# The modulation of a decoder layer: one part between projection tiles, none in the sample attention, five page slots

### What does this kernel compute?

```python
mod = einsum('bd,de->be', silu(c), w_ada) + b_ada        # w_ada: 2048 x 12288, six parts of 2048
shift1, scale1, gate1, shift2, scale2, gate2 = split(mod, 6)
h = rmsnorm(x) * (1 + scale1) + shift1
q_nsa, kv_nsa, g_nsa, q_dil, kv_dil, g_merge = project(h, w_in)
# prompt: compressed, selected, window and dilated attention
# sample: the same against caches; the selected pages of each sample lie in a paged pool (page_table)
x = x + gate1 * (merge(o_nsa, o_dil) @ w_out)
x = x + gate2 * swiglu(rmsnorm(x) * (1 + scale2) + shift2)
y = rmsnorm(x)
```

### What was edited?

One part more is computed before the prompt attention: the fourth, in 8 steps behind projection tiles 5, 9, 13 and so on to 33. Its weights go through the one buffer that lies over `x`. The prompt attention holds parts 5 and 6 whole (16 steps, units 0 to 16), and the sample attention holds none. The buffer over `x` becomes the fifth page slot from the start of the sample attention on; the slots of pages and dilated rows are dealt out anew.

```diff
--- before.py
+++ after.py
@@ -342,8 +342,8 @@
     kcS, vcS = (at(CMP0 + n * B * P, B * P).rearrange("p (b n) -> p b n", n=P) for n in range(2))
     Ed, PTd = S[0][:, 0:408], PTs[0][:, 0:6 * P]
     oRd = [at(KSB[2], 1024).rearrange("p (b f) -> p b f", f=P), at(KSB[0], P)]
-    SLOT_OF = [0, 3, 1, 2] * 2 + [0, 3, 4, 1, 2, 0, 3, 4]
-    USE_BEFORE = {8: 4, 9: 5, 11: 6, 12: 7, 13: 8, 14: 9, 15: 10}
+    SLOT_OF = [0, 4, 1, 2, 3, 0, 4, 1, 2, 3, 0, 1, 4, 2, 3, 0]
+    USE_BEFORE = {5: 0, 6: 1, 7: 2, 8: 3, 9: 4, 10: 5, 11: 7, 12: 6, 13: 8, 14: 9, 15: 10}
 
     def g_slot(w):
 
@@ -391,8 +391,8 @@
     ADA_PARTS, ADA_K = 6, 2
     ADA_STEPS = KT // ADA_K
     NA = ADA_PARTS * ADA_STEPS
-    ADA_FIRST, ADA_LAST, ADA_NORM = 3, 3, 2
-    NA1, NA2, NA3 = ADA_FIRST * ADA_STEPS, ADA_LAST * ADA_STEPS, NA - 4
+    ADA_FIRST, ADA_LAST, ADA_NORM = 3, 4, 2
+    NA1, NA2 = ADA_FIRST * ADA_STEPS, ADA_LAST * ADA_STEPS
     X_OF_STEP = [a * 5 // 4 for a in range(NA1)]
     ROW_AT = {X_OF_STEP[(p + 1) * ADA_STEPS - 1] + 1: p for p in range(ADA_FIRST)}
     NORM_AT = X_OF_STEP[ADA_NORM * ADA_STEPS - 1] + 1
@@ -402,7 +402,7 @@
 
     def ada_slot(a):
 
-        return a % 3 if a < NA1 else 3 if a < NA2 or a >= NA3 else (a - NA2 + 3) % 4
+        return a % 3 if a < NA1 else 3 if a < NA2 else (a - NA2 + 3) % 4
 
     def ada_block(a):
         at_ = (ring0, ring0 + SLOT, ring0 + 2 * SLOT, xT0)[ada_slot(a)]
@@ -410,7 +410,7 @@
 
     def ada_banks(part_):
 
-        return (bank[3], bank[1]) if part_ < ADA_FIRST else (bank[1], bank[1]) if part_ < ADA_LAST else (bank[6], bank[7]) if part_ < ADA_PARTS - 1 else (bank[6], bank[6])
+        return (bank[3], bank[1]) if part_ < ADA_FIRST else (bank[1], bank[1]) if part_ < ADA_LAST else (bank[6], bank[7])
     merge_high, wout_high = ffn_high[0:3], ffn_high[3:] + ffn_high[0:3]
     late = region + (KT + 4) * T
     x_high = tiles_at((late + 7 * T, 8), (late + 19 * T, 5), (spare + 4096, 3), (late, 7), (late + 15 * T, 4), (spare + 4096 + 3 * T, 1))
@@ -439,7 +439,7 @@
     x_ts = mem[:, region + 4 * D:region + 5 * D]
     vec_rows = mem[:, region + 5 * D:region + 5 * D + 2 * P].rearrange("p (u f) -> p u f", u=2)
     assert region + 5 * D + 512 <= fourth
-    rows_of_tiles = {ADA_PARTS - 1: last_row}
+    rows_of_tiles = {p: mem[:, tmV0:tmV0 + 512] for p in range(ADA_FIRST, ADA_LAST)}
 
     def ada_row(part_):
 
@@ -544,11 +544,11 @@
     UNITS = [("d", qt, h) for h in range(HG) for qt in range(QT)] + [("n", qt, g) for g in range(G) for qt in range(QT)]
     ND = HG * QT
     NU = len(UNITS)
-    NF = NA3 - NA2
+    NF = NA - NA2
     UNIT_OF_STEP = {NA2 + i: i * 9 // 8 for i in range(NF)}
-    PART_END = {UNIT_OF_STEP[(p + 1) * ADA_STEPS - 1]: p for p in range(ADA_LAST, ADA_PARTS - 1)}
+    PART_END = {UNIT_OF_STEP[(p + 1) * ADA_STEPS - 1]: p for p in range(ADA_LAST, ADA_PARTS)}
     TURN_AT = {10: ADA_LAST, 21: ADA_LAST + 1}
-    assert max(PART_END) < 17 and 2 * (NA - NA3) == B
+    assert max(PART_END) < 17
 
     third_e = mem[:, CONST["dilmask"][0]:CONST["dilmask"][0] + EW]
 
@@ -600,7 +600,7 @@
 
         for c, (col, n) in enumerate(CHUNKS):
             if c < 4:
-                sp.wait_ge(*pe_.at("ada", NA1 - 3 if c < 2 else NA1 - 2))
+                sp.wait_ge(*pe_.at("ada", max(a for a in range(NA1) if ada_slot(a) == c // 2)))
             else:
                 sp.wait_ge(*pe_.at("acc", c - 4))
             sp.dma_start(chunk_piece(chunk_low(c), c, F32), rows(w_in, slice(col, col + n))).then_inc(*proj_in[c % 4].mark("proj", c, by=16))
@@ -620,7 +620,7 @@
         for a in range(NA2 + 1, NA2 + 4):
             sp.wait_ge(*pe_.at("acc", NT - 2 if a == NA2 + 1 else NT - 1))
             ada_load(a)
-        for a in range(NA2 + 4, NA3 + 1):
+        for a in range(NA2 + 4, NA):
             sp.wait_ge(*pe_.at("ada", a - 4))
             ada_load(a)
             if a == NA2 + 13:
@@ -631,7 +631,7 @@
         def dil_load(w):
 
             kv, q = (w - 8) // 4, w % 4
-            sp.wait_ge(*(pe_.at("used", USE_BEFORE[w]) if w in USE_BEFORE else pe_.at("ada", NA - 1)))
+            sp.wait_ge(*pe_.at("used", USE_BEFORE[w]))
             for b in (2 * q, 2 * q + 1):
                 for g, (_, d) in enumerate(DIL):
                     src = i_[f"cache_dil{g + 1}_kv"][0, b].rearrange("(n r) s h d -> n r s (h d)", r=d)[:, 0, kv]
@@ -644,9 +644,6 @@
             if b >= 4:
                 sp.wait_ge(*pe_.at("win_used", b - 4))
             sp.dma_start(win_v[b % 4], rows_of_window[:, :, 1, :]).then_inc(*win_v_in[b % 4].mark("use", b, by=16))
-            if b and b % 2 == 0:
-                sp.wait_ge(*pe_.at("ada", NA3 + b // 2 - 1))
-                ada_load(NA3 + b // 2)
         for w in (8, 9, 10, 13, 11, 12, 14, 15):
             dil_load(w)
 
@@ -658,9 +655,9 @@
                     sp.dma_start(slot(2)[kv * DH:(kv + 1) * DH, 0:8, :], head_rows(kv, slice(0, CW))).then_inc(w_ld["merge"][2], 16)
                 sp.dma_start(slot(2)[:, 8:12, :], rows(w_bd, slice(0, CW))).then_inc(w_ld["merge"][2], 16)
         for s in range(3):
-            sp.wait_ge(*pe_.at("used", (11, 12, 14)[s]))
+            sp.wait_ge(*pe_.at("used", (11, 13, 14)[s]))
             merge_load(s, (C_MERGE, C_MERGE + D, 0)[s])
-        sp.wait_ge(*pe_.at("used", 15))
+        sp.wait_ge(*pe_.at("used", 12))
         sp.dma_start(x_all, x_kept).then_inc(x_back, 16)
         with sp.Fori(1, 8) as i:
             cols = [sp.snap(i * CW + C_MERGE), sp.snap(i * CW + (C_MERGE + D))]
@@ -729,10 +726,10 @@
             for w in range(B):
                 if w == 0:
                     pool.wait_ge(*dve_.at("sample_q"))
-                elif w < 4:
-                    pool.wait_ge(*pe_.at("ada", NA3 - (1, 3, 2)[w - 1]))
+                elif w < 5:
+                    pool.wait_ge(*pe_.at("ada", NA - 5 + w))
                 else:
-                    pool.wait_ge(*pe_.at("used", w - 4))
+                    pool.wait_ge(*pe_.at("used", USE_BEFORE[w]))
                 src = i_["cache_sel_kv"][0].rearrange("n (j t) s h d -> (n j) (t s h d)", j=8)
                 pool.indirect_dma_start(at(g_slot(w), SLOT), None, src, bass.IndirectOffsetOnAxis(runs[:, w:w + 1], 0))\
                     .then_inc(*slot_pages[SLOT_OF[w]].mark("use", w, by=16))
@@ -1181,11 +1178,9 @@
                     dil_scores(z - 1)
         pe.wait_ge(*act_.at("o", NU - 1))
         pe.wait_ge(*dve_.at("max", NU - 1))
-        pe.wait_ge(*dve_.at("mod", ADA_PARTS - 2))
+        pe.wait_ge(*dve_.at("mod", ADA_PARTS - 1))
         for b in range(B):
             turn_keys(b)
-            if b % 2:
-                ada(NA3 + b // 2)
             if b % 2 == 0 and b:
                 pair_probs(b // 2 - 1)
             key_scores(b)
@@ -1193,7 +1188,6 @@
                 pair_values(b // 2 - 1)
         dil_steps(0, 6)
         pair_probs(3)
-        ada_turn(ADA_PARTS - 1)
         dil_steps(6, 9)
         pe.wait_ge(*dve_.at("pt", "s", 3))
         turn(bank[2][0:8, 0:P], stat_m.rearrange("p c r -> p (c r)"), ident)
@@ -1218,7 +1212,6 @@
             last = mm(out, vcS[0:NBS, b, :], ptc[0:NBS, b * H:(b + 1) * H], start=False, stop=True)
         last.then_inc(*pe_.mark("oT"))
         pe.wait_ge(*dve_.at("dp"))
-        pe.wait_ge(*dve_.at("mod", ADA_PARTS - 1))
         for g in range(NG):
             last = turn(bank[6][:, g * P:(g + 1) * P], Ed[:, g * P:(g + 1) * P], ident)
         last.then_inc(*pe_.mark("dpt", 0))
@@ -1423,7 +1416,7 @@
         cp(peb[0:64, :], bank[1][0:64, 0:2]).then_inc(*act_.mark("peb"))
         def weights_high(n):
             if n < 2:
-                act.wait_ge(*pe_.at("ada", NA1 - 1))
+                act.wait_ge(*pe_.at("ada", max(a for a in range(NA1) if ada_slot(a) == 2)))
             act.wait_ge(*proj_in[n % 4].at("proj", n))
             if n >= 2:
                 act.wait_ge(*pe_.at("acc", n - 2))
@@ -1672,8 +1665,6 @@
                 probs_copy(b // 2 - 1)
                 values_copy(b // 2 - 1)
         for z in range(0, NG * B, 2):
-            if z == 2:
-                ada_out(ADA_PARTS - 1)
             if z == 4:
                 exponentials(3)
             if z == 6:
@@ -2239,7 +2230,6 @@
         for z in range(1, NG * B, 2):
             if z == 7:
                 probs_copy(3)
-                ada_mod(ADA_PARTS - 1)
             if z == 9:
                 dve.wait_ge(*pe_.at("stats"))
                 link(v.tensor_reduce(st_m[0:8, :], bank[2][0:8, 0:P].rearrange("p (g c) -> p c g", g=4), AX.X, ALU.max))
```

### What did one profiled run look like?

How to read it: one execution, slowest core, us unless ns; L and a number is a source line. 1 busy time by engine, 2 the same in 40 slices (tenths; PEclk the granted TensorE clock), 3 DMA queues, 4 the chain that set the end, 5 groups by cost and what they waited for, 6 DMA issues and landing times.

```text
span 1916.7 us, 35711 instructions
## 1 busy us (share of the span) xinstructions
PE 1847.8 (96%) x15367; PEld 1699.5 (89%) x15367; DVE 972.4 (51%) x1620; ACT 750.2 (39%) x1102; POOL 59.2 (3%) x110
## 2 busy tenths in 40 slices
PE   7998999999999889999999989999999999999997
PEld 4555999999954657999999989999999999999996
DVE  3336556664368434544447674444444444745454
ACT  3336434344345433533334353333333333633332
POOL 0000000000000000000000000000000000000000
PEclk9999999999999898999999999999999999999998
DMA  9999667767699699978788767777778887788871
GB/s 389 404 424 366 218 181 194 184 179 190 211 423 401 226 374 300 311 219 273 219 273 286 264 215 272 272 271 263 263 263 269 271 272 240 239 291 269 288 270 45
DMA packets 343844, 516.66 MB, mean 270 GB/s; under 512 B 9041, under 2 KB 318713, under 8 KB 326953
## 3 DMA queue, kind: packets, MB, share of 16 engines
q1 hardware_dynamic: 323746, 371.69, 58.5%
q0 software_dynamic: 5248, 125.73, 16.6%
q10 hardware_dynamic: 14752, 17.83, 3.5%
HBM read 506.32 MB, written 101.07 MB: 317 GB/s over the span
## 4 chain that ended last, share of the span: by engine, by line
PE 89%; DMA 6%; DVE 4%; ACT 1%; issue 1%; SPq 0%; DVEq 0%; ACTq 0%
PE bank L1265 19%; PE bank L1266 19%; PE bank L1267 19%; PE bank L932 5%; PE bank L933 5%; PE bank L934 5%; DMA piece<-in_w_ada 4%; PE bank L823 3%; PE bank L860 2%; DMA mem<-in_cache_sel_kv,runs 1%; PE bank L849 1%; PE bank L1089 1%; PE bank L1160 1%; PE bank L982 1%; PE bank L790 1%
## 5 line engine op out<-in xcount | busy, mean ns | idle before, releaser
L1265 PE MATMUL bank<-piece,piece 128*128 128x264 f32 x3040 | 863.9, 284 | 0.9 <-DVE piece L2283 0.9
L1266 PE MATMUL bank<-piece,piece 128*128 128x264 f32 x3040 | 864.6, 284 | 0.0
L1267 PE MATMUL bank<-piece,piece 128*128 128x264 f32 x3040 | 863.1, 284 | 0.0
L2283 DVE TENSOR_TENSOR piece<-piece,piece 128x2048 fp32r<-128x2048 f32 (+2 forms) x216 | 440.8, 2053 | 471.6 <-ACT piece L1701 471.6
L1701 ACT CAST piece<-piece 128x2048 fp32r<-128x2048 f32 (+2 forms) x216 | 369.1, 1716 | 540.2 <-PE bank L1267 492.7
L1265 PEld LDWEIGHTS bank<-piece,piece 128*128 128x128 f32 x3040 | 572.2, 188 | 1.8 <-DVE piece L2283 1.6
L1267 PEld LDWEIGHTS bank<-piece,piece 128*128 128x128 f32 x3040 | 572.4, 188 | 0.0
L1266 PEld LDWEIGHTS bank<-piece,piece 128*128 128x128 f32 x3040 | 571.7, 188 | 0.0
L932 PE MATMUL bank<-piece,piece 128*128 128x264 f32 (+1 forms) x816 | 234.8, 288 | 0.0
L933 PE MATMUL bank<-piece,piece 128*128 128x264 f32 (+1 forms) x816 | 232.2, 285 | 0.0
L934 PE MATMUL bank<-piece,piece 128*128 128x264 f32 (+1 forms) x816 | 231.6, 284 | 0.0
(11 more groups left out here) (352 smaller groups left out, 1310.3 us busy)
## 6 DMA issues: line engine op xcount, KB each, us to landing
piece<-in_w_ada SPq DMA_DIRECT2D x48, 2048.0 KB, 14.0
out_s_dil<-in_cache_dil_kv POOLq DMA_DIRECT2D x64, 1023.5 KB, 6.4
piece<-in_w_in SPq DMA_DIRECT2D x50, 1024.0 KB, 5.7
piece<-in_w_gate SPq DMA_DIRECT2D x22, 2048.0 KB, 9.8
piece<-in_w_up SPq DMA_DIRECT2D x22, 2048.0 KB, 8.4
piece<-in_w_down SPq DMA_DIRECT2D x32, 1408.0 KB, 7.7
piece<-in_w_in SPq DMA_DIRECT2D x16, 2048.0 KB, 9.0
piece<-in_w_out SPq DMA_DIRECT2D x8, 2048.0 KB, 8.5
```

Of the source, the lines that this page charges most:

```text
L1265: mm(out, w_high[:, k, :], half_tile(x_high[k]), start=(start and k == first_tile), stop=False)
L1266: mm(out, w_high[:, k, :], half_tile(x_low[k]), start=False, stop=False)
L1267: last = mm(out, w_low[:, k, :], half_tile(x_high[k]), start=False, stop=(stop and k == len(x_high) - 1))
L2283: v.tensor_tensor(half_chunk(a, k_tiles, f, CW), raw, half_chunk(buffer, k_tiles).bitcast(F32), ALU.subtract)\
```

### What were the times without the change?

| | us |
|---|---|
| median of 3 runs | 1916.89 |
| lowest, highest run | 1913.49, 1920.48 |
| span of the profiled execution | 1916.7 |
| TensorE (PE) busy | 1847.8 (96%) |
| VectorE (DVE) busy | 972.4 (51%) |
| ScalarE (ACT) busy | 750.2 (39%) |

### What was expected?

It took TensorE to bound the projection and the sample attention's end to hang on TensorE's order. 16 - 7.4 - 6.0 - 0.6 - 5 = -3 us, plus a possible 1 us from the clock, gave 1913 us, range 1904 to 1922.

### Faster or slower?

New time over old: 1.0117, so slower.

The changed kernel takes 1938.74 us (median of 4 runs, 1936.62 to 1940.73) against 1916.39 us for the kernel before, now also a median of 4 runs: the ratio is 1.0117, 95% interval 1.0101 to 1.0134, so it is 22 us slower. The profiled execution spans 1936.8 us, 20.1 us more than before.

What follows compares the result with a forecast made beforehand.

Steps and rivals of the forecast that it cites:

- The projection: Between projection tiles, TensorE pays eight added steps in full, 8 x 1.85 = 14.8 us; with transposes, 16 us added.
- The sample attention: Four steps leave, 7.4 us back; TensorE's two page waits go, 6.0 us; the sixth part's transposes go, about 0.6 us.
- The prompt attention: Four steps leave, at most 7.4 us back; as they partly filled TensorE's gaps, 5 us was counted.
- their wait for weights: Early modulation steps keep their pace under full DMA, so TensorE's wait of 1.7 us for modulation weights stays.
- The clock: Granted clock, 0.94 between 650 and 700 us, may give a further 1 us back where waits vanish.
- the strongest way to a slower kernel: VectorE holds the prompt attention, nothing back there; projection weights delayed: +6 us, 1923 us; chance of slower 0.18.
- 4 us for delayed weights in the projection: In the slower case, 2 MB loads delay the projection's weights by 0.5 us at each of eight places.

### Why was the prediction wrong?

The forecast was 1913 us, some 4 us faster; the kernel took 1938.7 us, 22 us slower. The main cause of the result: eight modulation steps went to the projection, where TensorE pays each in full (16.7 us), and the prompt attention, which four of them left, became 14.2 us longer and not 5 us shorter, 11.8 us of it at one modulation step whose weights were held up by page gathers. Only the sample attention gave time back, 12.5 us.

- **The projection: +16 us was forecast, +16.7 us came.** The step was read rightly: TensorE is busy without a gap there, so each step of 1.85 us counts. With the eight steps cut to a sixth of their matmul time, and all their loads kept, the stage lost 12.9 us; so it is TensorE's time, and the extra weight loads fit in the free DMA share, as forecast.
- **The sample attention: -14 us was forecast (7.4 for four steps, 6.0 for two waits for pages, 0.6 for transposes), -12.5 us came.** The waits for pages, 6.0 us, are gone from the trace; TensorE's waits for VectorE there grew from 1.1 to 3.3 us. No run takes the terms of this sum apart.
- **The prompt attention: -5 us was forecast, +14.2 us came. This is the step that failed**, in two places.
  - The prediction said that the modulation steps keep their pace and that their wait for weights stays at 1.7 us. It became 12.0 us, and 10.0 us of it one wait in unit 15. The prediction put four gathers "right behind the last modulation step". The change lets them start behind the last four steps, one behind each (`NA - 5 + w` in the diff), so the second and third page gather start behind the fourth and third last modulation step, while the weights of the last two are still under way. The DMA engines were full (share 1.01 in that stretch before, as the prediction itself quoted), so 4 MB of pages that nobody needs until the sample attention, 77 us after the second of them starts, held up 2 MB that TensorE waited for. With all four gathers held back behind the last step, as the prediction described them, and nothing else changed, that wait fell to 0.8 us, the prompt attention to 133.2 us and the time from 1938.7 to 1925.0 us.
  - It counted 5 us back for four steps that leave. They gave nothing: the units from 16 to 23 took 36.3 us with five steps among them, and take 38.1 us with one, whether the late wait stands ahead of them or not. The prediction named what spoke for this (VectorE busy 36.95 of 50 us between 600 and 650 us, TensorE idle 7.9), and still took two thirds of the steps' time. Cutting the four late steps of the kernel before to a sixth gave nothing either: these units took 37.8 us and that kernel became 5.8 us slower, of which its trace puts 0.9 us in the prompt attention. Split at the scores of unit 20, the traces, one of each kernel, read as follows (length in us, then the granted clock):

| kernel | units 16 to 20, two of the four steps | units 20 to 23, the other two |
|---|---|---|
| before | 23.5, 0.93 | 12.9, 1.00 |
| changed | 23.6, 0.77 | 14.5, 0.67 |
| changed, gathers held back | 23.5, 0.85 | 14.6, 0.65 |
| before, the four steps cut short | 23.5, 0.78 | 14.4, 0.76 |

From unit 16 to unit 20 the length does not move, however many steps TensorE has there: it hangs on VectorE, which is busy some 20.3 us of it in all four kernels, and through which the chain of waits of the kernel before runs from 599 to 620 us. From unit 20 to unit 23 TensorE is busy 12.77 of 12.86 us in the kernel before, so these two steps lay on its path; without them it waits, and many of the products that are left run at the lower clock (16 of them take 1.98 us with the gathers held back, 1.09 us before), which costs more than the two steps.

- **The clock: 1 us was forecast to come back where waits vanish, at the start of the sample attention. It did not come:** the granted clock of the sample attention is 0.94 before and after; it was 0.98 with the gathers held back. In the prompt attention it fell from 0.92 to 0.83, at the wait of 10 us first and then from unit 16 to unit 23, where fewer modulation steps are left.

What the prediction named as the strongest way to a slower kernel had half of it: a prompt attention that VectorE holds, where the four steps come back as nothing. The time it gave, 1923 us, is near what the kernel takes with the gathers held back, 1925.0 us, but partly by luck: it holds 4 us for delayed weights in the projection, where TensorE waits for no load in the trace. The collision of gathers and weights was in neither sum.

The collision makes up most of the distance to the range, which ended at 1922 us: with the gathers held back the kernel is 9.2 us above the 1915.8 us that the kernel before took beside it, ratio 1.0042, interval 1.0024 to 1.0060, and 3 us outside the range. Where these 9.2 us lie stage by stage stays open: its traced execution spans 1918.7 us, only 2.0 us more than that of the kernel before.

### What carries over to other kernels?

A step that was moved out of a stage with gaps gave nothing back here, and in the stage without gaps it was paid in full; so price the two places apart, each from its own idle time. Where the DMA engines are full, a load that is made to start earlier takes its bytes from the loads under way, so ask for each new start time which transfer is then due, and hold the one that is needed late behind it.

### What did the runs show of the hardware?

TensorE's clock has two levels in these traces, 1.2 and 2.4 GHz. After 10 us without work it was at the lower one, and the same step took 3.64 us in place of 1.92. Less work for TensorE in a stage with waits went with a slower clock there: with four steps of the kernel before cut short, 0.77 in place of 0.95 from unit 16 to unit 23, and these units took 37.8 us in place of 36.3. The Trainium skill, in "TensorE: Matmul & The Clock Gate", section "Part 1: The HAM clock gate", says of this: "the default state is throttled, and activity releases the throttle." The rows agree: the lower rate behind the wait, and less of the full rate where work was taken out.

Transfers of two queues shared full DMA engines and moved no more in all: while SyncE's load of 2 MB was under way, two gathers of GpSimd took 44.6% of the engines at 420 GB/s in all, and the load landed after 30.2 us; with these gathers held back it landed after 21.0 us.
